# PEER on Trainium2: streaming the whole expert tables against fetching the chosen rows by indirect loads

### What is the reference?

```python
D_MODEL, PEER_HEADS, PEER_NKEYS, PEER_TOPK, PEER_DKEY = 1024, 8, 128, 16, 128   # 128 * 128 = 16384 experts

def peer_ffn(hn, wq, subkeys, down, up):          # hn: 1 x 256 x 1024; down, up: 16384 x 1024
    B, T, D = hn.shape
    N = B * T
    H, K = PEER_HEADS, PEER_TOPK
    xt = hn.reshape(N, D)
    q = (xt @ wq).reshape(N, H, 2, PEER_DKEY // 2)
    s = jnp.einsum('nhpd,hpkd->nhpk', q, subkeys).astype(jnp.float32)
    s_half, i_half = lax.top_k(s, K)
    cand_s = (s_half[:, :, 0, :, None] + s_half[:, :, 1, None, :]).reshape(N, H, K * K)
    cand_i = (i_half[:, :, 0, :, None] * PEER_NKEYS + i_half[:, :, 1, None, :]).reshape(N, H, K * K)
    top_s, pos = lax.top_k(cand_s, K)
    eidx = jnp.take_along_axis(cand_i, pos, axis=-1)
    gate = jax.nn.softmax(top_s, axis=-1)
    # for each chunk of 128 tokens: xc, ec = eidx, gc = gate
    u = down[ec]
    act = jax.nn.gelu(jnp.einsum('cd,chkd->chk', xc, u).astype(jnp.float32)) * gc
    return jnp.einsum('chk,chkd->cd', act.astype(up.dtype), up[ec])

# in the block
h = h + peer_ffn(rms_norm_2(h, norm_ffn), peer_wq, peer_subkeys, peer_down, peer_up)
return rms_norm_2(h, norm_final)
```

### Which lines change?

The tables are no longer streamed. VectorE works out the picks of two heads of one tile of 128 tokens at a time (32 picks for each token, "a pair of heads", eight such pairs in all) and writes the row numbers. GpSimd then issues, for each of the 2 x 128 picks, one indirect load of 128 down rows (one row of 4 KB for each token, 512 KB in all) into a ring of five and one of 128 up rows into a ring of nine: 512 loads. VectorE takes the dot product of each down tile with the normed tokens, ScalarE applies GELU and the gate to four picks at a time and spreads each weight onto a diagonal matrix, and TensorE adds the up rows by multiplying that diagonal with them in plain float32, two matmuls of 512 columns for each pick. The dense scores, the high and low parts, the one-hot rows and the gating of the table are gone. The final norm of the first tile of tokens is moved to a point inside the work of the second. Beside this some semaphores are merged and a few scratch areas moved.

```diff
-    arrays["peer_down_2"] = inputs["peer_down_2"].reshape(NKEYS, P, KT, P).transpose(0, 3, 2, 1).reshape(NKEYS, P, D)
+    for name in ("peer_down_2", "peer_up_2"):
+        arrays[name] = inputs[name][0]
...
+        PICKS_OF = PH * TOPK
+        NDOWN, NUP = 5, 9
+        down_rows = [piece(D * r, D) for r in range(NDOWN)]
+        up_rows = [piece(D * (NDOWN + r), D) for r in range(NUP)]
+        QUAD = 4
+        QUADS = TT * PICKS_OF // QUAD
+        PAIRS = TT * PH // 2
+        PICKED = 2 * TOPK
+        PAIR_QUADS = PICKED // QUAD
...
+        STEPS_OF, FIRST_OUT = 11, QUADS // TT + 4
...
@@ TensorE (expert_scores, turn_indices, gate_group and expert_out are removed)
+            def weigh(k):
+                pe.wait_ge(S("weights_spread"), k + 1)
+                t = k // (QUADS // TT)
+                for x in range(QUAD):
+                    j = QUAD * k + x
+                    pe.wait_ge(S(f"up_in_{j % NUP}"), 16 * (j // NUP + 1))
+                    for c in range(2):
+                        mm = nc.tensor.matmul(bank[4 + 2 * t + c][:, :], lhsT=diag_w[:, k % 2, x, :],
+                                              rhs=up_rows[j % NUP][:, 512 * c:512 * c + 512],
+                                              start=j % PICKS_OF == 0, stop=j % PICKS_OF == PICKS_OF - 1)
+                mm.then_inc(S("rows_used"), 1)
...
@@ ScalarE (table_hi, gelu, scale_hot, gate_ahead and expert_hi are removed)
+            def spread_weights(k):
+                act.wait_ge(S("dots_done"), QUAD * (k + 1))
+                four = slice(QUAD * k, QUAD * k + QUAD)
+                chain(nc.scalar.activation(hidden[:, four], dots[:, four], ACT.Gelu_apprx_tanh))
+                act.wait_ge(S("gates_ready"), k // PAIR_QUADS + 1)
+                for j in range(QUAD * k, QUAD * k + QUAD):
+                    ins = nc.scalar.activation(weight[:, j:j + 1], hidden[:, j:j + 1], ACT.Copy, scale=gates[:, j:j + 1])
+                chain(ins)
+                if k >= 2:
+                    act.wait_ge(S("rows_used"), k - 1)
+                for x in range(QUAD):
+                    j = QUAD * k + x
+                    ins = nc.scalar.activation(diag_w[:, k % 2, x, :], ident[:, :], ACT.Copy, scale=weight[:, j:j + 1])
+                ins.then_inc(S("weights_spread"), 1)
...
@@ VectorE (table_lo, make_hot, gate_tile, gate_behind and expert_lo are removed)
+            def choose(n, step):
+                t, head = n // (PAIRS // TT), 2 * (n % (PAIRS // TT))
+                if step < 4:
+                    best_keys(t, 2 * head + step)
+                elif step == 4:
+                    pair_sums(t, 2 * head)
+                elif step < 7:
+                    best_sums(t, head + step - 5)
+                elif step == 7:
+                    shift_gates(n)
+                    rows_and_columns()
+                elif step < 10:
+                    key_numbers(t, 2 * head, step - 8)
+                else:
+                    row_numbers(n)
+
+            def dot(j):
+                dve.wait_ge(S(f"down_in_{j % NDOWN}"), 16 * (j // NDOWN + 1))
+                if j >= 2:
+                    dve.wait_ge(S("dots_done"), j - 1)
+                nc.vector.scalar_tensor_tensor(out=spare[:, j % 2, :], in0=down_rows[j % NDOWN], scalar=1.0,
+                                               in1=xg[:, j // PICKS_OF, :], op0=ALU.mult, op1=ALU.mult,
+                                               accum_out=dots[:, j:j + 1]).then_inc(S("dots_done"), 1)
...
+            for step in range(STEPS_OF):
+                choose(0, step)
+            for j in range(TT * PICKS_OF):
+                n, x = j // PICKED, j % PICKED
+                dot(j)
+                if n + 1 < PAIRS and x < STEPS_OF:
+                    choose(n + 1, x)
+                if n == 0 and x == 0:
+                    norm_gates(0)
+                if n + 1 < PAIRS and x == PICKED - 2:
+                    norm_gates(n + 1)
+                if j == QUAD * FIRST_OUT:
+                    add_picked(0)
+                if j == QUAD * FIRST_OUT + 14:
+                    norm_final(0)
+            add_picked(1)
+            norm_final(1)
...
@@ GpSimd
+            pool.wait_ge(S("peer_scores"), 8)
+            for j in range(TT * PICKS_OF):
+                if j % PICKED == 0:
+                    pool.wait_ge(S("rows_picked"), j // PICKED + 1)
+                if j >= NDOWN:
+                    pool.wait_ge(S("dots_done"), j - NDOWN + 1)
+                nc.gpsimd.indirect_dma_start(out=down_rows[j % NDOWN], out_offset=None, in_=w["peer_down_2"],
+                                             in_offset=bass.IndirectOffsetOnAxis(ap=pick_rows[:, j:j + 1], axis=0)).then_inc(
+                                                 S(f"down_in_{j % NDOWN}"), 16)
+                if j >= NUP:
+                    pool.wait_ge(S("rows_used"), (j - NUP) // QUAD + 1)
+                nc.gpsimd.indirect_dma_start(out=up_rows[j % NUP], out_offset=None, in_=w["peer_up_2"],
+                                             in_offset=bass.IndirectOffsetOnAxis(ap=pick_rows[:, j:j + 1], axis=0)).then_inc(
+                                                 S(f"up_in_{j % NUP}"), 16)
...
@@ SyncE
-            for n in range(TILES):
-                if n >= PR:
-                    sp.wait_ge(S("table_used"), n - PR + 1)
-                src = dn[n] if n < NKEYS else upt[n - NKEYS]
-                sp.dma_start(tab[n % PR], src).then_inc(landed[n % PR][0], 16)
...
-    nc = _bacc.Bacc("TRN2", target_bir_lowering=False, num_devices=1, dynamic_dma_scratch_size=1024)
+    nc = _bacc.Bacc("TRN2", target_bir_lowering=False, num_devices=1, dynamic_dma_scratch_size=2048)
```

More of the change, by code:

```diff
@@ L132, in lay_out @@
     arrays = {name: a for name, a in inputs.items()
-              if name not in PACKED and (name not in in_rows or name in ("b_in", "g_ffn"))}
+              if name not in PACKED and (name not in in_rows or name in ("b_in", "g_ffn", "norm_ffn_2"))}
     arrays["vec_rows"] = np.concatenate(rows)
@@ new lines, in build @@
+        QUAD = 4
[3 more added lines that the diff above has]
+        PAIR_QUADS = PICKED // QUAD
+        xg = scratch(7168, TT, D)
+        gpeer = scratch(9216, D)
+        gfin = scratch(10240, D)
+        sc = scratch(11264, 16, NKEYS)
+        tv = scratch(13312, TT, 16, TOPK)
+        tif = scratch(13824, TT, 16, TOPK)
+        ti = scratch(14336, TT, 16, TOPK).bitcast(U32)
+        NCAND = 4 * TOPK + 12 * 4
+        cand = scratch(14848, 2, NCAND)
@@ new lines, in build @@
+        ci = scratch(15104, 2, TOPK).bitcast(U32)
+        cab = scratch(15136, 4, PICKED).bitcast(U32)
+        cabf = scratch(15264, 4, PICKED)
+        low_rows = scratch(15392, PICKED)
+        eq = scratch(15424, PICKED, TOPK)
+        keys_of = scratch(15936, 2, PICKED)
+        diag_w = scratch(16000, 2, QUAD, P)
+        pick_rows = small[:, 1328:1584].bitcast(U32)
+        cv = small[:, 0:256].rearrange("p (t a k) -> p t a k", t=TT, a=PH)
+        gates = small[:, 256:512]
+        top_sum = small[:, 512:560].rearrange("p (c a) -> p c a", c=3)
@@ L418, in build @@
+        dots = small[:, 560:816]
+        hidden = small[:, 816:1072]
+        weight = small[:, 1072:1328]
+        spare = nT[:, :, :].rearrange("p (x k) t -> p x (k t)", x=2)
+        squares = gpeer
         iota16 = iota[:, 0:TOPK]
+        STEPS_OF, FIRST_OUT = 11, QUADS // TT + 4
         SCORES_ORDER = (4, 6, 5, 7)
-        SCORES_COPIED = {q: n + 2 for n, q in enumerate(SCORES_ORDER)}
-        TOP_TILES, GATE_FROM, GROUPS_OF_4 = 73, 78, T // 4
-        piece_cost = [1.8] * (TT * 16) + [3.8] + [1.3] * (TT * PH - 1) + [4.6] + [3.8] * 8
@@ L424, in build @@
[L424 to L439, removed]
+        SCORES_COPIED = {q: n + 1 for n, q in enumerate(SCORES_ORDER)}
         first, later = weight_slots()
@@ L1507, in _ @@
                                 mm.then_inc(S("peer_scores"), 1)
[L1509 to L1563, removed]
-                        if x == 1:
-                            pe.wait_ge(S("expert_lo"), u + 1)
-                        if x == 2:
-                            pe.wait_ge(S("table_lo"), n + 1)
-                        for c in range(4):
-                            mm = products(x, c)
-                mm.then_inc(S("table_used"), 1)
@@ L1572, in _ @@
-            for t in range(NKEYS):
-                expert_scores(t)
-                if t == TOP_TILES + 2:
-                    turn_indices()
-                for g in gates_at[t]:
-                    gate_group(g)
-            for u in range(NKEYS):
-                expert_out(u)
+            def weigh(k):
[9 more added lines that the diff above has]
+                mm.then_inc(S("rows_used"), 1)
@@ L1581, in _ @@
+            pe.wait_ge(S("scores_copied"), 4)
+            for k in range(QUADS):
+                weigh(k)
         @block.scalar
@@ L2013, in _, with exp_gates @@
-            expert_hi(0)
-            expert_hi(1)
```

(95 more changed lines are left out.)

241 lines of the change are left out of this document (30 added, 211 removed).

### What did one profiled run look like?

The page is one execution under the profiler, slowest core; times in us unless marked ns, Lnnn a source line. Parts: engine busy times, 40 slices in busy tenths (PEclk is TensorE's granted clock), DMA queues, the critical chain, the costliest instruction groups (busy, mean ns, idle before and its releaser), DMA issues.

```text
span 1889.7 us, 26480 instructions
## 1 busy us (share of the span) xinstructions
PE 1684.9 (89%) x10821; PEld 1332.6 (71%) x10821; DVE 893.6 (47%) x1524; ACT 717.7 (38%) x1435; POOL 26.3 (1%) x39
## 2 busy tenths in 40 slices
PE   6999987567666777899999999999999999999998
PEld 6988553233323324589658699999999988888886
DVE  4673320000000001327633369998888976666665
ACT  4552121010101001334534254435777755455454
POOL 2000000000000000010000000000000000000000
PEclk9999988888888878999999999999999999999999
DMA  9534459999999999414040135545444355555554
GB/s 346 188 134 149 178 231 421 421 421 421 421 421 421 421 421 384 169 48 154 1 178 12 56 123 183 185 157 180 145 134 131 127 167 193 195 191 193 196 191 144
DMA packets 84169, 418.38 MB, mean 221 GB/s; under 512 B 13070, under 2 KB 15811, under 8 KB 51151
## 3 DMA queue, kind: packets, MB, share of 16 engines
q1 hardware_dynamic: 73440, 398.59, 56.3%
q10 hardware_dynamic: 10606, 18.06, 2.8%
HBM read 415.55 MB, written 1.06 MB: 220 GB/s over the span
## 4 chain that ended last, share of the span: by engine, by line
PE 69%; DMA 19%; DVE 7%; PEld 2%; ACT 1%; issue 1%; SPq 1%; PEldq 0%; ACTq 0%; DVEq 0%
DMA arena<-in_w_dram 19%; PE bank L1549 18%; PE bank L1520 17%; PE bank L861 10%; PE bank L741 5%; PE bank L1083 4%; PE bank L1537 3%; PE bank L1234 2%; PE bank L1001 1%; PEld bank L861 1%; DVE tab_lo L2518 1%; SPq L2697 1%; DVE nT L693 1%; PE bank L553 1%; PE bank L578 1%
## 5 line engine op out<-in xcount | busy, mean ns | idle before, releaser
L2518 DVE TENSOR_TENSOR tab_lo<-arena,tab_hi 128x1024 fp32r<-128x1024 f32 x256 | 312.3, 1224 | 115.7 <-ACT tab_hi L1950 113.7
L1083 PE MATMUL bank<-arena 128*32 128x512 f32 x1536 | 230.5, 754 | 143.4 <-DMA arena<-in_w_dram 141.8
L1950 ACT CAST tab_hi<-arena 128x1024 fp32r<-128x1024 f32 x256 | 267.5, 1046 | 0.5 <-PEq L484 0.5
L1083 PEld LDWEIGHTS bank<-arena 128*32 128x32 f32 x1536 | 63.8, 133 | 282.6 <-issue 280.6
L1520 PE MATMUL bank<-x_hi,tab_lo 128*128 128x256 f32 x1024 | 145.1, 285 | 3.9 <-DVE tab_lo L2518 3.9
L1520 PE MATMUL bank<-x_hi,tab_hi 128*128 128x256 f32 x1024 | 148.3, 288 | 0.0
L2192 DVE TENSOR_TENSOR arena<-arena,bank 128x512 f32<-128x512 f32 x8 | 5.5, 688 | 299.9 <-PE bank L1101 299.9
L1520 PE MATMUL bank<-nT_lo,tab_hi 128*128 128x256 f32 x1024 | 144.5, 284 | 0.0
L1549 PE MATMUL bank<-tab_hi,e_hi 128*128 128x512 f32 x512 | 137.4, 389 | 1.8 <-DVE arena L2557 1.8
L1549 PE MATMUL bank<-tab_hi,e_lo 128*128 128x512 f32 x512 | 137.3, 389 | 0.0
L1549 PE MATMUL bank<-tab_lo,e_hi 128*128 128x512 f32 x512 | 137.3, 389 | 0.0
(11 more groups left out here) (409 smaller groups left out, 2305.1 us busy)
## 6 DMA issues: line engine op xcount, KB each, us to landing
arena<-in_w_dram SPq DMA_DIRECT2D x192, 1024.0 KB, 21.0
arena<-in_peer_down_dram SPq DMA_DIRECT2D x128, 512.0 KB, 3.8
arena<-in_peer_up_dram SPq DMA_DIRECT2D x128, 512.0 KB, 4.3
arena<-in_packed_first_dram SPq DMA_DIRECT2D x28, 1024.0 KB, 7.7
arena<-in_packed_later_dram SPq DMA_DIRECT2D x28, 1024.0 KB, 7.3
arena<-in_mem_w_dram ACTq DMA_DIRECT2D x8, 1024.0 KB, 9.7
arena<-in_packed_later_dram SPq DMA_DIRECT2D x2, 816.0 KB, 15.0
arena<-in_packed_later_dram SPq DMA_DIRECT2D x2, 768.0 KB, 20.0
```

Source lines behind the costliest of these rows:

```text
L1083: mm = nc.tensor.matmul(dst[SLOTS * e:SLOTS * e + SLOTS, :], lhsT=lhsT, rhs=moe_weights(step, e)[:, k, :], start=k == 0 and step in (0, 2, ...
L1950: nc.scalar.copy(tab_hi[n % HI][:, :], tab[n % PR]).then_inc(S("table_hi"), 1)
L2518: nc.vector.tensor_tensor(tab_lo[n % PR][:, :], tab[n % PR], tab_hi[n % HI][:, :].bitcast(F32), ALU.subtract).then_inc(S("table_lo"), 1)
```

### How fast was the old version?

| | |
|---|---|
| time, median of 3 runs | 1894.45 us (1890.5 to 1894.59) |
| span of the profiled execution | 1889.7 us |
| TensorE busy | 1684.9 us (89%) |
| VectorE busy | 893.6 us (47%) |
| ScalarE busy | 717.7 us (38%) |
| GpSimd busy | 26.3 us (1%) |
| read from HBM | 415.55 MB, 220 GB/s over the span |
| first score product of a down tile | 1098.6 us |
| last product of an up tile ends | 1880.8 us |

### Did it help?

Slower: a run takes 0.71% more time than it did.

The changed kernel takes 1906.47 us (1900.62 to 1911.69, 4 runs) against 1892.47 us of the kernel before: a ratio of 1.0071, interval 1.0044 to 1.0098. It is slower by 0.7%, about 14 us; 1840 us were forecast.

| | after |
|---|---|
| TensorE busy | 1447.6 us (76%) |
| VectorE busy | 747.9 us (39%) |
| GpSimd busy | 602.6 us (32%) |
| first indirect load issued | 1114.1 us |
| last one issued | 1875.5 us |

The account below looks back on a forecast made before the run. The prediction took the indirect loads' transfers as the bound: 1099 us before the stage, about 20 us choosing, 5 us first load, 691 us of loads, about 18 us ending and 5 us between span and time: 1838 us, given as 1840 (1765 to 2040).

Parts of the forecast that it names:

- TensorE's dense products bound the stage before, and some 782 us of path go away.: From 1099 us to the end TensorE bounds the kernel before; removing its products takes away about 782 us of the path.
- A load costs 1.35 us, a little above the transfers' 1.25 us at 421 GB/s, 691 us in all.: Stage of indirect loads: at least 1.25 us each (638 us) at the best rate; 1.35 us taken for scattered rows, 691 us.
- 1.8 us, 2070 us: GpSimd issuing: at 1.8 us a load, 512 loads take 922 us, ending at 2070 us; slower was given 0.35.
- 1838: Whole kernel: the forecast's sum in us, with 691 us of loads, before rounding to 1840 us.
- The break-even that the prediction named: Stage of indirect loads: the bound at which nothing is gained is 1.46 us a load.
- The engines fit under the load time, so they do not count.: Beside 691 us of loads: VectorE 329 us plus roughly 100 us of choosing, TensorE 225 us, ScalarE some 180 us.
- 329 predicted: VectorE in the new stage: 256 dot products of 1.28 us are 329 us.
- 225 us predicted: TensorE in the new stage: 512 float32 matmuls at 0.44 us are 225 us.
- The ring should just hold: 16 us for six picks against a turn of 12 us.: Up ring: a load may go about six picks (16 us) after its quad's down load; landing through matmuls take about 12 us.
- 20 us to the first load, 5 us to its landing, 18 us at the end.: Around the loads: about 20 us choosing the first heads, 5 us first load, about 18 us last quad, final norm and store.

### Why was the prediction wrong?

The forecast was 1840 us, faster by 3%; the measured time is 1906.47 us, slower by 0.7%. The time lies inside the range given (1765 to 2040 us), but on the other side of 1892 us.

**Main cause.** 512 indirect loads follow one another at 1.49 us each, 762 us in all; with 16 us ahead of the first issue (from 1098.6 us, where the dense stage began) and 22 us behind the last that is 800 us, and the dense stage took 791 us. That pace is set by GpSimd, which issues the loads, and by the depth of the up ring, not by the DMA engines. An undisturbed issue takes 0.94 us and 0.30 us pass until the next, but the average issue took 1.13 us (274.1 and 302.2 us for 256 each), since VectorE's dot products, which read both operands from SBUF, ran beside it; and for 41 us GpSimd waited for a slot of the up ring, which TensorE frees late. Four kernels with the same 512 loads of the same rows show it:

| | dot product reads SBUF twice | one operand in PSUM |
|---|---|---|
| rings of 5 and 9 slots | 1906.5 us, 2.98 us a pick | 1892.3 us, 2.91 us a pick |
| ring of 12 pairs of slots | 1855.7 us, 2.81 us a pick | 1804.9 us, 2.60 us a pick |

Each repair alone gives 14 or 51 us, both give 102 us: the two limits lie nearly at the same pace, and taking one away uncovers the other (a pick is one down and one up load; its time is the mean distance of the down issues). With rows halved to 2 KB and nothing else changed the kernel took 1907.4 us; with neighbouring rows in place of scattered ones 1909.7 us; with half the descriptor space 1908.9 us. So bytes, scatter and descriptor space are not the cause. And with 2 KB rows, whose transfers keep the DMA engines busy for 0.62 of the time, the operand in PSUM alone took the kernel from 1907.4 to 1808.1 us.

Step by step:

- *TensorE's dense products bound the stage before, and some 782 us of path go away.* Right: between 1098 and 1890 us of the kernel before TensorE was busy for 778 of 792 us, and none of that work is left. (The last up product ends at 1882.1 us and not, as the table ahead has it, at 1880.8.)
- *A load costs 1.35 us, a little above the transfers' 1.25 us at 421 GB/s, 691 us in all.* This is the step that failed. I took the transfers as what sets the pace, and GpSimd's issuing stood in the sum at nothing; its price was seen only as a rival ("1.8 us, 2070 us"). It is 1.24 us a load undisturbed, and 1.13 + 0.28 = 1.41 us as the kernel runs it; with the waits for the ring 1.49 us. 762 in place of 691 us is the whole miss: 1838 + 71 = 1909 us. The break-even that the prediction named, 1.46 us a load, was right, and the kernel fell just beyond it.
- *The engines fit under the load time, so they do not count.* They do fit, but the conclusion is wrong for both. VectorE's dot products took 314 us (329 predicted) and were not late, but VectorE stretched GpSimd's issues by (1.071 + 1.181 - 2 x 0.935) x 256 = 98 us; with one operand of the dot product in PSUM (948 and 944 ns on average) about 6 us of that are left. TensorE's share was mis-sized: 225 us predicted, 540 us measured. The 512 float32 matmuls leave 1024 rows in the trace, two for each, so the row of 0.44 us that the forecast took for a matmul (91.5 us for 208 rows) is half of one. At that price they would be 451 us; the rest is the clock, granted at 0.85 to 0.88 on average. A float32 matmul of 512 columns cost 1.05 us here.
- *The ring should just hold: 16 us for six picks against a turn of 12 us.* Wrong by more than half: a turn takes about 19 us. The trace of the changed kernel shows one; the columns are start, duration and what ran (the chain of waits):

```profile
1403.70 6.01 DMA arena<-in_peer_down_dram,small
...
1409.85 1.23 DVE nT L2442 x2
...
1415.82 1.25 DVE nT L2442 x2
1417.07 0.02 issue
1417.09 0.21 ACT small L1886
...
1417.53 0.66 ACT small L1889 x3
1418.19 0.02 issue
1418.21 1.29 ACT arena L1895 x4
1419.50 0.04 issue
1419.55 8.63 PE bank L1493 x16
1428.17 0.30 issue
1428.47 1.35 POOL arena L2546
```

  The last down load of this group of four picks was issued at 1409.08 us and its matmuls ended at 1428.17 us, 19 us later; only then did GpSimd issue the up load that had waited for the slot. Over the middle of the stage the median turn is 18.9 us: 6.4 us from the issue to the dot product (a load lands after 6.2 us and not 3.8 us), 1.2 us of dot product, 2.5 us of ScalarE, and 8.8 us for the 16 rows of the group's eight matmuls, where 0.44 us a matmul had given 3.5 us. At 2.5 us a pick (the transfers' best) six picks are 15 us, so the ring holds the loads back before the transfers do: with a turn of 18.9 us it lets a pick through about every 3.0 us (an estimate: six picks and one load of 1.24 us must cover the turn and the 0.3 us behind it). With the operand in PSUM, where the dot products no longer stretch the issues, GpSimd's waits for TensorE between 1150 and 1700 us rose from 31 to 87 us. Whether the ring of nine would have held with matmuls at the price that the forecast took is not shown.
- *20 us to the first load, 5 us to its landing, 18 us at the end.* Right: the first load was issued at 1114 us, and from the start of the last issue to the end of the span were 23 us.

The Trainium skill, page "SBUF — State Buffer", section "Who interferes with whom", says that a VectorE instruction with two inputs in SBUF contends with a GpSimd instruction that reads SBUF, and that one with at most one SBUF input, outside the modes that use two ports, does not. The runs agree, if an indirect load counts as such a reader (its row numbers lie in SBUF, which no run separates from its other work): in the trace an issue took up to 1.99 us beside dot products with two SBUF operands and at most 1.00 us beside more than 0.2 us of one with one operand in PSUM. The same section infers that a `tensor_tensor` with both inputs in SBUF leaves descriptor generation alone, since it takes only the shared read interface. For indirect loads the measurement says otherwise: with the dot product's operand in PSUM 12 issues still took over 1.1 us, up to 1.42 us, and 11 of them ran beside the choosing's `tensor_tensor` instructions with both inputs in SBUF, as here (start and duration in us):

```profile
1424.38 0.69 DVE L2404 TENSOR_TENSOR arena<-arena,iota 128x512 f32<-128x512 f32 x1
1424.55 1.33 POOL L2556 DMA_INDIRECT arena<-in_peer_up_dram,small  x1 [0.30 <-issue]
1425.10 0.69 DVE L2407 TENSOR_TENSOR arena<-arena 128x512 f32<-128x512 f32 x1
```

### What carries over to other kernels?

Before a stream of transfers is costed by its bytes, cost its issue: here 0.94 us plus 0.30 us for each indirect load of 128 rows, whatever the row's length, so fetch what is needed together in one wide row: with the same ring of twelve picks, 256 loads of 8 KB rows took 1788.7 us and 512 loads of 4 KB rows 1855.7 us. When VectorE works beside indirect loads that GpSimd has no time to spare for, keep one operand of its large instructions in PSUM; and work out the ring's depth from the whole turn, with the landing time of the new kind of load, not of the old, and with the price of a whole matmul: count how many rows of the trace one instruction of the program leaves before you divide by rows. A DMA share of 0.96 is no proof that the transfers are the limit; halving the bytes is a cheap test.

### What did the runs show of the hardware that I had not expected?

- An issue of an indirect load takes 0.93 to 0.95 us for rows of 2, 4 and 8 KB alike, and up to 1.99 us beside a VectorE instruction with both operands in SBUF. Other instructions of that kind do the same: with the dot product's operand in PSUM issues took up to 1.42 us beside the choosing's, and in the kernel with both repairs one took 1.63 us beside the final norm's, of 1024 columns.
- The DMA share read 0.94 to 0.97 at 350 GB/s and 1.02 at 407 GB/s: it counts the time that packets are under way, and tells little of what is left. Saturated, loads of 4 KB rows reached 407 GB/s and 8 KB rows 415 GB/s between 1250 and 1700 us.
- A float32 matmul of 512 columns leaves two rows in the trace and cost 1.05 us here (539.9 us for 512). The eight of a group took between 7.1 and 10.0 us, median 8.8.
- TensorE, with gaps between groups of matmuls (busy for about 71% of the stage), was granted a mean clock of 0.85 to 0.88 in the changed kernel, between its two levels of 1.2 and 2.4 GHz; in the dense stage before, without gaps, it was 0.98 to 1.00.
